# Decoder block on eight cores: weight loads placed earlier, copies moved to ScalarE, two orders of work changed

### Which function is being tuned?

```
ada = silu(c) @ w_ada + b_ada            -> sh1, sc1, gt1, sh2, sc2, gt2
h = rmsnorm(x, norm1_g) * (1 + sc1) + sh1
q, k, v, glu, gates = split(h @ w_in)    # 512, 512, 512, 1024, 2048 columns
a = differential attention, 4 heads, causal, with relative bias; rmsnorm; @ w_o_attn
u = u_lin * sigmoid(u_gate)              # the two halves of glu
u = causal depthwise conv, 31 taps; layernorm; silu;   cv = u @ w_o_conv + b_o_conv
x = x + gt1 * ((sigmoid(g_attn) * a + sigmoid(g_conv) * cv) @ w_out)
h2 = rmsnorm(x, norm2_g) * (1 + sc2) + sh2
fg, fu = split(h2 @ w_ffn_in)            # 2 x 2816 columns
x = x + gt2 * ((silu(fg) * fu) @ w_ffn_out)
out = rmsnorm(x, final_g)
```

### What was edited?

- w_qk of head 0 is loaded after the first norm tile, not after the fourth; w_qk of heads 2 and 3 is issued at attention steps 20 and 44, not 36 and 72.
- The relative bias table's reversal on TensorE (the matmul of `J_f` with `hank`) stands in the third v tile, not ahead of the first.
- The copies of k out of PSUM, and those of the glu transposes, are ScalarE's, not VectorE's.
- Two convolution gates are put among the transposes back, and all later gates run two ahead of w_o_conv; a q or k piece that is drawn into the layer norm's stretch counts 2 more in the plan.
- In the second half of the FFN the last two quarters of w_ffn_out are taken row tile by row tile, with two more buffers for their weights, and the final norm's steps move accordingly.

```diff
-    rest += [("xt", q, ct) for q in range(2) for ct in range(4)]
-    rest += [(k, i, 0) for i in range(32) for k in ("cg", "co")]
+    rest += [("xt", 0, 0), ("xt", 0, 1), ("cg", 0, 0), ("xt", 0, 2), ("xt", 0, 3), ("xt", 1, 0), ("cg", 1, 0),
+             ("xt", 1, 1), ("xt", 1, 2), ("xt", 1, 3)]
+    for i in range(32):
+        rest.append(("co", i, 0))
+        if i + 2 < 32:
+            rest.append(("cg", i + 2, 0))
...
                     if h + 1 < NH and qk[h + 1]:
                         item = qk[h + 1].pop(0)
+                        credit -= GAP_COST
...
+GAP_COST = 2
...
-        WO = [V(191 * KB, BF16, NF, 256), V(o_AN + 4 * KB + 512, BF16, NF, 256)]
+        WO = [V(191 * KB, BF16, NF, 256), V(o_AN + 4 * KB + 512, BF16, NF, 256),
+              V(o_HT + 16 * KB, BF16, NF, 256), V(o_U, BF16, NF, 256)]
         OUTS = [V(o_BW + 4 * KB, F32, 1024), V(o_A + 28 * KB, F32, 1024)]
+
+        WO_AT = [0, 1, 0, 1, 0, 1, 2, 3]
+        WO_USE = [1, 1, 2, 2, 3, 3, 1, 1]
+        OUT_ORDER = [[(nq, t) for nq in range(4) for t in range(8)],
+                     [(nq, t) for nq in range(2) for t in range(8)] + [(nq, t) for t in range(8) for nq in (2, 3)]]
...
-            if n >= 2:
+            if n >= 6:
+                g.wait_ge(p_fu, 88)
+            elif n >= 2:
                 g.wait_ge(p_fo, 8 * (n - 1))
-            e.dma_start(out=WO[n % 2], in_=tile(wfo_d, n % 4, NF)).then_inc(d_wo[n % 2], 16)
+            i = WO_AT[n]
+            e.dma_start(out=WO[i], in_=tile(wfo_d, n % 4, NF)).then_inc(d_wo[i], 16)
...
-                if t == 3:
+                if t == 0:
...
-                if s_ in (36, 72):
-                    h = s_ // 36 + 1
+                if s_ in (20, 44):
+                    h = 2 if s_ == 20 else 3
                     g.wait_ge(p_f, NUM[("k", h - 2, 3)] + 1)
                     qk_load(h)
...
             load_wo(e, g, 5)
-            for nq in range(4):
-                if nq in (1, 2):
-                    load_wo(e, g, 4 + nq + 1)
-                if nq == 3:
-                    for t in range(8):
-                        g.wait_ge(v_tvf, 8 + t + 1)
-                        half_power(rsC[:, 8 + t:9 + t], tvC[:, 8 + t:9 + t], 1, g_rsf)
+            load_wo(e, g, 6)
+            load_wo(e, g, 7)
+            for t in range(8):
+                g.wait_ge(v_tvf, 8 + t + 1)
+                half_power(rsC[:, 8 + t:9 + t], tvC[:, 8 + t:9 + t], 1, g_rsf)
...
+                if t == 2:
+                    pe.wait_ge(d_hank, 16)
+                    pe.wait_ge(v_t4, 1)
+                    for h in range(NH):
+                        i = e.matmul(bank(6 + h // 2)[:, (h % 2) * 256:(h % 2 + 1) * 256], lhsT=J_f, rhs=hank[:, h, :])
+                    pe.inc(i, p_eb)
...
-            pe.wait_ge(d_hank, 16)
-            pe.wait_ge(v_t4, 1)
-            for h in range(NH):
-                i = e.matmul(bank(6 + h // 2)[:, (h % 2) * 256:(h % 2 + 1) * 256], lhsT=J_f, rhs=hank[:, h, :])
-            pe.inc(i, p_eb)
...
-                for nq in range(4):
-                    pe.wait_ge(d_wo[(4 * hf + nq) % 2], 16 * ((4 * hf + nq) // 2 + 1))
-                    for t in range(8):
+                for nq, t in OUT_ORDER[hf]:
+                        pe.wait_ge(d_wo[WO_AT[4 * hf + nq]], 16 * WO_USE[4 * hf + nq])
                         if fo - 32 * hf >= 6:
                             pe.wait_ge(v_fo, fo - 5)
                         for f in range(NF):
                             i = e.matmul(bank(fo % 6)[:, 0:256], lhsT=ACTT[:, f, t * 128:(t + 1) * 128],
-                                         rhs=WO[(4 * hf + nq) % 2][:, f, :], start=(f == 0), stop=(f == NF - 1))
+                                         rhs=WO[WO_AT[4 * hf + nq]][:, f, :], start=(f == 0), stop=(f == NF - 1))
...
                 if t == 0:
+                    a_.wait_ge(g_z, 3)
+                if t == 3:
                     a_.wait_ge(p_eb, 1)
                     a_.inc(e.activation(out=EB.rearrange("p a b -> p (a b)"), in_=ps[:, 6 * 512:8 * 512], func=AF.Exp), a_eb)
-                    a_.wait_ge(g_z, 3)
                 a_.wait_ge(p_v, t + 1)
                 a_.inc(e.copy(out=VA[:, t, :, 0:128], in_=bank(t % 4).rearrange("p (h v) -> p h v", v=128)), a_v)
                 if t % 4 == 3:
                     evict("q", 0, t // 4)
+                    evict("k", 0, t // 4)
...
+                elif kind == "k":
+                    a_.wait_ge(p_f, NUM[key] + 1)
+                    a_.inc(e.copy(out=KT[a % 2][:, b * 512:(b + 1) * 512], in_=bk), a_k)
+                elif kind == "ut":
+                    a_.wait_ge(p_f, NUM[key] + 1)
+                    a_.inc(e.copy(out=UT[:, 8 * a:8 * a + 8, 2:130],
+                                  in_=bank_bf(fbank(key)).rearrange("p (a b) -> p a b", b=128)), a_ut)
...
-                elif kind == "k":
-                    cp(KT[a % 2][:, b * 512:(b + 1) * 512], bk, v_k)
...
-                elif kind == "ut":
-                    cp(UT[:, 8 * a:8 * a + 8, 2:130], bank_bf(fbank(key)).rearrange("p (a b) -> p a b", b=128), v_ut)
...
-                        tt(THF[t % 2][:, 0:256], bank(fo % 6)[:, 0:256], gt2bc[:, cs], ALU.mult, done=v_fo)
+                        tt(THF[fo % 2][:, 0:256], bank(fo % 6)[:, 0:256], gt2bc[:, cs], ALU.mult, done=v_fo)
                         v.own()
-                        tt(X1[n][:, cs], X1[n][:, cs], THF[t % 2][:, 0:256], ALU.add, done=(v_fx if nq == 3 else None))
-                        if hf == 1 and nq == 3:
-                            if t >= 2:
-                                final_scale(n - 2)
-                            if t >= 1:
-                                final_mean(n - 1)
+                        tt(X1[n][:, cs], X1[n][:, cs], THF[fo % 2][:, 0:256], ALU.add, done=(v_fx if nq == 3 else None))
+                        if hf == 1 and nq == 2 and t >= 1:
+                            final_mean(n - 1)
+                        if hf == 1 and nq == 3 and t >= 1:
+                            final_scale(n - 1)
                         fo += 1
                         if hf == 0 and nq * 8 + t + 2 in N2_STEP:
                             norm2_scale(N2_STEP[nq * 8 + t + 2])
                         if hf == 0 and nq * 8 + t in N2_STEP:
                             evict("n2", N2_STEP[nq * 8 + t], 0)
             final_mean(NT - 1)
-            final_scale(NT - 2)
             final_scale(NT - 1)
```

More of the change, by code:

```diff
@@ L382, in build_nc @@
         d_fw = [sem("d_fw%d" % i) for i in range(2)]
-        d_wo = [sem("d_wo%d" % i) for i in range(2)]
+        d_wo = [sem("d_wo%d" % i) for i in range(4)]
         d_out = [sem("d_out%d" % i) for i in range(2)]
@@ L391, in build_nc @@
         p_fa, p_fu, p_fo = sem("p_fa"), sem("p_fu"), sem("p_fo")
+        a_k, a_ut = sem("a_k"), sem("a_ut")
         a_cth, a_cp1, a_lam, a_eb, a_sq1, a_v, a_p = (sem("a_cth"), sem("a_cp1"), sem("a_lam"), sem("a_eb"), sem("a_sq1"), sem("a_v"), sem("a_p"))
@@ L398, in build_nc @@
         v_tv1, v_xs1, v_ht = [sem("v_" + n) for n in ("tv1", "xs1", "ht")]
-        v_q, v_k, v_u, v_ut, v_cv, v_tvl, v_xn, v_u2, v_y, v_an = [sem("v_" + n) for n in (
-            "q", "k", "u", "ut", "cv", "tvl", "xn", "u2", "y", "an")]
+        v_q, v_u, v_cv, v_tvl, v_xn, v_u2, v_y, v_an = [sem("v_" + n) for n in (
+            "q", "u", "cv", "tvl", "xn", "u2", "y", "an")]
         v_bm, v_oe, v_rr, v_woa, v_ya, v_gb, v_gt, v_x1 = [sem("v_" + n) for n in (
@@ L410, in build_nc @@
         block = es.enter_context(nc.Block())
-        freed_by = {"q": (v_q, a_q), "k": (v_k,), "gg": (a_tg,), "gl": (v_u,), "ut": (v_ut,), "cv": (v_cv,), "xt": (a_xz,),
+        freed_by = {"q": (v_q, a_q), "k": (a_k,), "gg": (a_tg,), "gl": (v_u,), "ut": (a_ut,), "cv": (v_cv,), "xt": (a_xz,),
                     "cg": (a_cg,), "co": (v_y,), "tail": (v_an,), "n2": (a_h2,), "gt": (v_gt,)}
@@ L750, in scores @@
                     pe.wait_ge(a_q, 4 * h + 4)
-                    pe.wait_ge(v_k, 4 * h + 4)
+                    pe.wait_ge(a_k, 4 * h + 4)
                 if s_ >= 2:
@@ L822, in piece @@
                 elif kind == "cv":
-                    pe.wait_ge(v_ut, a // 2 + 1)
+                    pe.wait_ge(a_ut, a // 2 + 1)
                     pe.wait_ge(g_bw, a + 1)
@@ L1241, in evict @@
                 bk = bank(fbank(key))
-                if kind in ("q", "k", "gl", "ut", "cv", "co", "tail"):
+                if kind in ("q", "gl", "cv", "co", "tail"):
                     v.wait_ge(p_f, NUM[key] + 1)
@@ L1320, in _ @@
                     evict("q", 0, t // 4 - 2)
-                    evict("k", 0, t // 4 - 2)
             norm_affine(3)
@@ L1324, in _ @@
                 evict("q", 0, t)
-                evict("k", 0, t)
             for s_ in range(len(PLAN)):
```

### Where does the old version spend its time?

The page is one execution under the profiler, slowest core; times in us unless marked ns, Lnnn a source line. Parts: engine busy times, 40 slices in busy tenths (PEclk is TensorE's granted clock), DMA queues, the critical chain, the costliest instruction groups (busy, mean ns, idle before and its releaser), DMA issues.

```text
span 1164.0 us, 18725 instructions; the slowest of 8 cores (1154.5 to 1164.0 us)
## 1 busy us (share of the span) xinstructions
PE 1004.9 (86%) x6440; PEld 586.8 (50%) x6538; DVE 613.2 (53%) x1139; ACT 389.4 (33%) x668; POOL 257.6 (22%) x337
## 2 busy tenths in 40 slices
PE   0189888789574899899999999999999999999993
PEld 0144555565433455454444444444598644445883
DVE  6534776754567436445678654343454345444335
ACT  0365554455236755553143221111110122221002
POOL 2211675675433125321011010000000000000001
PEclk9999998999887899999999999999999999999997
DMA  8992454600410001608100744447422054656223
GB/s 252 277 251 44 128 155 134 171 10 11 67 29 1 10 10 21 108 1 190 46 1 1 180 88 81 82 84 125 77 51 51 1 109 95 122 117 128 51 52 144
DMA packets 23959, 103.54 MB, mean 89 GB/s; under 512 B 2839, under 2 KB 3900, under 8 KB 19388
## 3 DMA queue, kind: packets, MB, share of 16 engines
q0 software_dynamic: 8688, 49.81, 24.7%
q1 hardware_dynamic: 15180, 52.54, 13.9%
HBM read 142.18 MB, written 8.39 MB: 129 GB/s over the span
## 4 chain that ended last, share of the span: by engine, by line
PE 72%; DMA 9%; DVE 6%; issue 5%; POOL 3%; ACT 2%; SPq 1%; DVEq 0%; POOLq 0%; ACTq 0%
PE ps L950 13%; PE ps L954 13%; PE ps L965 12%; PE ps L841 5%; PE ps L874 4%; PE ps L901 4%; DMA mem<-w_adaT 4%; PE ps L808 4%; PE ps L782 3%; PE ps L736 2%; PE ps L848 2%; PE ps L879 2%; DMA mem<-w_qk 2%; DMA scr<-mem 1%; PE ps L758 1%
## 5 line engine op out<-in xcount | busy, mean ns | idle before, releaser
L1140 DVE SCALAR_TENSOR_TENSOR mem<-mem,ps 128x512 f32<-128x512 f32 (+1 forms) x224 | 153.8, 687 | 208.9 <-ACT mem L1119 147.2
L950 PE MATMUL ps<-mem 128*128 128x512 bf16 x689 | 164.9, 379 | 3.6 <-DVE mem L1143 2.7
L954 PE MATMUL ps<-mem 128*128 128x512 bf16 x690 | 165.1, 379 | 0.7
L965 PE MATMUL ps<-mem 128*128 128x256 bf16 x1408 | 155.3, 273 | 2.1 <-DVE mem L1140 2.1
L1022 ACT ACTIVATE mem<-ps 128x1024 bf16<-128x1024 f32 x112 | 113.7, 1021 | 103.6 <-PE ps L758 103.3
L965 PEld LDWEIGHTS ps<-mem 128*128 128x128 bf16 x1408 | 137.3, 98 | 18.8 <-issue 3.0
L1119 ACT ACTIVATE mem<-ps 128x512 f32<-128x512 f32 x88 | 52.5, 597 | 276.3 <-PE ps L950 276.3
L551 POOL TENSOR_TENSOR mem<-mem 128x1 f32<-128x1 f32 (+2 forms) x81 | 60.8, 750 | 281.4 <-DVE mem L1137 273.6
L950 PEld LDWEIGHTS ps<-mem 128*128 128x128 bf16 x704 | 68.7, 98 | 86.2 <-issue 3.8
L954 PEld LDWEIGHTS ps<-mem 128*128 128x128 bf16 x704 | 68.9, 98 | 83.0
L1143 DVE TENSOR_TENSOR mem<-mem 128x512 bf16<-128x512 bf16 (+5 forms) x194 | 94.0, 498 | 20.3 <-ACT mem L1025 7.5
(11 more groups left out here) (103 smaller groups left out, 1195.7 us busy)
## 6 DMA issues: line engine op xcount, KB each, us to landing
mem<-w_adaT SPq DMA_DIRECT2D x48, 512.0 KB, 4.5
mem<-w_ffn_in POOLq DMA_DIRECT2D x22, 1024.0 KB, 8.8
mem<-x SPq DMA_DIRECT2D x32, 512.0 KB, 15.7
mem<-w_ffn_out POOLq DMA_DIRECT2D x8, 1408.0 KB, 12.8
out<-mem SPq DMA_DIRECT2D x16, 512.0 KB, 2.7
mem<-w_gate POOLq DMA_DIRECT2D x16, 256.0 KB, 9.7
mem<-w_qk POOLq DMA_DIRECT2D x4, 512.0 KB, 11.4
mem<-w_glu POOLq DMA_DIRECT2D x1, 2048.0 KB, 20.2
```

Of the source, the lines that this page charges most:

```text
L950: i = e.matmul(bank(b), lhsT=w[:, kc, fi * 128:(fi + 1) * 128], rhs=H2[:, kc, tcx * 512:(tcx + 1) * 512], start=(kc == 0), stop=(kc == 7))
L954: i = e.matmul(bank(b + 1), lhsT=w[:, kc, 256 + fi * 128:384 + fi * 128], rhs=H2[:, kc, tcx * 512:(tcx + 1) * 512], start=(kc == 0), stop= ...
L965: i = e.matmul(bank(fo % 6)[:, 0:256], lhsT=ACTT[:, f, t * 128:(t + 1) * 128], rhs=WO[(4 * hf + nq) % 2][:, f, :], start=(f == 0), stop=(f ...
L1140: return v.inc(e.scalar_tensor_tensor(out=out, in0=in0, scalar=sc, in1=in1, op0=op0, op1=op1), done)
```

### How long did it take before?

| what | value |
|---|---|
| median of 3 runs | 1169.65 us (1167.46 to 1171.53) |
| the profiled execution's own time | 1165.73 us |
| its span on the slowest core | 1164.0 us |
| spans of the 8 cores | 1154.5 to 1164.0 us |
| TensorE (PE) busy | 1004.9 us, 86% |
| VectorE (DVE) busy | 613.2 us, 53% |
| ScalarE (ACT) busy | 389.4 us, 33% |
| GpSimd (POOL) busy | 257.6 us, 22% |

### Faster or slower?

Change in run time: -1.7%.

The changed kernel takes 1149.71 us (three executions, 1149.65 to 1149.89) against 1169.65 us, a ratio of 0.983 (95% interval 0.980 to 0.986): 19.9 us faster. The two profiled executions differ by less, 1165.73 against 1149.65 us, since the kernel before varies from one execution to the next by several us and its profiled one was a short one. In some executions of most kernels one die ran at a lower clock; the times in this document leave those executions out.

What follows compares the result with a forecast made beforehand. The prediction took TensorE to bound most of the span, so the change pays only where TensorE stands still. Its terms summed to 29 us less, from 1169.65 to about 1141 us, with a range of 1130 to 1155.

Steps and rivals of the forecast that it cites:

- two smaller terms: Two gates among the transposes back, forecast to gain 3 us, and the front before attention, forecast to gain 1 us.
- five terms: Gains forecast: w_qk load for head 3, 15 us; end, 8; transposes back, 3; k and glu copies, 2; front, 1.
- the two large terms: TensorE's wait for w_qk of head 3, 15 us with its low clock, and the kernel's end, 8 us.
- The load of w_qk: Attention, head 3: issued 28 steps earlier, the load removes TensorE's wait, 14 us, and 1 us more for the low clock.
- The tail: Kernel's end: with tiles 4.8 us apart, about 3.5 us instead of 11.6 follow the last matmul; 8 us gained.
- The term for the transposes back: Transposes back, where TensorE waits 9.1 us for ScalarE: two gates fill a gap but add their tanh; 3 us gained.
- The front's term: Before attention: the 9.3 us bias table wait goes, but its matmuls stay and w_qk comes ahead of x; 1 us gained.
- a way to a slower kernel: Earlier loads delay w_adaT and x, added copies make ScalarE's exponentials late; near 1175 us, slower by over 0.3%: 0.02.
- The copies: k and glu copies moved to ScalarE relieve TensorE's short waits for VectorE; 2 us gained.
- The short waits named in the prediction: Short waits for VectorE, which the k and glu copies on ScalarE were to relieve; 2 us.

### Why was the prediction right: the two large waits went as read, and two smaller terms had the wrong sign?

Forecast were 29 us in five terms, 1141 us with a range of 1130 to 1155; measured were 19.9 us and 1149.71 us. The time lies in the range because the two large terms, 23 of the 29 us, held. The two whose sign was wrong put the time 9 us above the estimate, and only the width of the range took that up.

**The load of w_qk is the main cause, and its size was read rightly.** The prediction took 15 us for TensorE's wait for the w_qk of head 3: 14 for the wait and 1 for the low clock. With only the two loads put back to steps 36 and 72, the changed kernel took 1166.03 us instead of 1149.71, so they are worth 16.3 us, against 19.9 for the whole change. In that run TensorE waited 14.3 us in one piece, and steps 73 to 78 took 28.5 us instead of 12.4. This wait could be counted in full because during it VectorE, ScalarE and GpSimd also had next to nothing to do, so nothing else was about to become the limit. The clock added about 2 us rather than 1: as many matmul records were 13.39 us busy at a granted clock of 0.70 and 10.40 us at 1.00. The Trainium skill, "TensorE: Matmul & The Clock Gate", section "HAM oscillation — how this bites in real kernels", says of a kernel whose matmuls wait for DMAs that the clock drops to its lower level (1.2 of 2.4 GHz) in the wait, so the matmuls after it start slow. This trace agrees: the granted clock was 0.50 from 318 us on, while TensorE stood still, still 0.50 when its matmuls had begun again at 329 us, and 1.00 from 336 us on.

The load was also slow. GpSimd issued it directly behind four loads of w_gate, and it took 17.2 us to land where the median of the four w_qk loads is 10.2. In the changed kernel none of the four took over 10.3 us. That the loads ahead of it are what slowed it is likely, but no run moved them alone.

**The tail was right to a tenth.** The prediction replaced the 11.6 us between the last matmul and the last scaling by 3.5, a gain of 8 us. The trace shows 3.5 us on all eight cores. With the old order of the last two quarters alone put back it was 12.0 to 12.6 us, and the kernel took 9.7 us more, so the gain was 1.7 us above the forecast. The reading was that stores, not arithmetic, set the end: the final squares write into the two output buffers, so they wait for the stores of two tiles before. Six of the eight squares waited for a store when the row tiles came 2.4 us apart, and one of eight, with no loss of time, when they came 4.8 us apart.

**The term for the transposes back had the wrong sign; this is the step that failed.** The prediction let two gates fill TensorE's gaps and gave 3 us for it, having said itself that ScalarE limits the stretch. Filling TensorE's gaps can't shorten a stretch that ScalarE sets; it can only add to ScalarE's work there or hold up its input. Attention steps 85 to 92, where these transposes stand, took 41.0 us after the change and 35.9 before. With the old plan put back ScalarE was busy for 24.99 of 25.17 us up to its last pass over the transposes, and TensorE for all of the 10.81 us behind it. In the changed kernel the first part took 31.75 us: ScalarE had 28.12 us of work in it, as the two gates and two exponentials more fell there, and stood idle for 3.6 us instead of 0.2. TensorE takes its pieces in one order and they share two PSUM banks, so a gate between two transposes waits for a bank (6.1 us in all), and the transposes that ScalarE needs next stand behind it. Moving both gates forward also left nothing between the last transposes and the first w_o_conv. There TensorE waited 6.4 us in one piece for VectorE, and behind that it ran at a granted clock of 0.78, so the second part was still 9.86 us long.

With the plan as a whole put back the kernel took 1146.95 us, 2.8 us less than with the change; over three executions of each the median core gained 4.8 us. With only the transposes put together again and both gates behind them it took 1146.05 us, 3.7 us less, and the steps 36.9 us. That run undoes the waits for a bank and the wait behind the transposes together, so how the loss divides between them stays open. From 3 us gained to 2.8 us lost, this term is 5.8 of the 9.1 us between forecast and measured.

**The front's term had the wrong sign too.** The prediction counted 1 us gained: the 9.3 us wait for the bias table gone, less the early w_qk load ahead of x. The first attention step came 2.3 us later instead (116.4 against 114.1 us). With the w_qk of head 0 issued after the fourth norm tile again the kernel took 1147.46 us, 2.3 us less, and the first attention step came at 113.6 us in the median of the cores; in the six kernels with the early load it came at 115.0 to 116.4 us. The load goes over DMA engines whose busy share is 0.99 between 30 and 60 us, and the first block of h, which needs w_adaT, is ready about 3 us later for it (58.03 against 55.09 us). The prediction had named just this, loads that delay w_adaT and x, as a way to a slower kernel; the other half of that way, late exponentials on ScalarE, did not come (steps 0 to 73 took 197.5 us before and 197.0 after). The Trainium skill, "DMA: Bandwidth & Descriptors", section "Issuing engines are not separate DMA queues", says that transfers run on the same 16 DMA engines and interleave whichever engine issued them; the trace agrees, since a load issued by GpSimd moved what waits for SyncE's loads by about 3 us. The 9.3 us wait for the bias table was worth next to nothing: with its matmuls moved and that load late, the first attention step came at 113.6 us where it had come at 114.1. TensorE waited for something else instead. On one core, compared in these two kernels, 7.7 us of the wait for the table were gone, and its waits for normalised tiles of x had grown by 5.7 us. Undoing that move alone was not tried.

**The copies gave the 2 us forecast.** With k and the glu transposes copied by VectorE again the kernel took 1151.87 us, 2.2 more. Between the kernels before and after, steps 0 to 73 differ by only 0.5 us (197.5 and 197.0), which had suggested that the copies were worth nothing; most of what they give lies behind those steps, 1.9 of 3.0 us between steps 73 and 92. The short waits named in the prediction were real: with the copies on VectorE TensorE waited for it 9.3 us longer between 110 and 400 us (45.2 and 35.9 us).

The parts put back one at a time add up to 16.3 + 9.7 + 2.2 - 2.8 - 2.3 = 23.1 us, 3.2 more than the change as a whole. How the parts overlap stays open, and so does a part of the small terms' size. The w_out stretch took 106.7 us before and 108.3 us after, but in the six other kernels, which are alike there, it took from 106.8 to 109.4 us. A difference of 1 or 2 us between single profiled executions can therefore be scatter.

### What carries over to other kernels?

A wait counts in full when all other engines are idle through it; here the earlier issue of two loads, of which only one was waited for, gave 16 of 20 us. Before moving work into another engine's gaps, ask which engine's work fills the stretch: if it is not the one with the gaps, the moved piece delays what feeds the busy engine, above all where pieces share a short ring of buffers. And a load moved forward is free only where the DMA engines are: at a busy share of 0.99 it delayed what others waited for by about 3 us.

### What did the runs show of the hardware that was not expected?

A stretch of matmuls got shorter while its mean clock got lower: steps 85 to 92 took 41.61 us at a granted clock of 0.79, 36.91 us at 0.77, and 35.98 us at 0.68. The mean hides two parts. In the shortest of the three the clock was 0.57 for 25.17 us, in which ScalarE was busy for 24.99 us, and 0.95 for the 10.81 us behind them, in which TensorE was busy throughout. A low clock in the first part went with TensorE's waits and was not what set the time. In the second part, which TensorE limits, the slowest of the three kernels ran at 0.78.
